# Reading up slots and odd down slots as float32 straight into the weight ring on GpSimd's queue, instead of casting them to memory first

## What was changed

Keys fu and every second fd key (g = 1, 3, 5 of each half) are "direct": 17 slots in each of the four tiles, 68 in all, are read by GpSimd's queue from `wst` (float32) into the ring as bf16. They are never cast to memory, which leaves 39 casts; the casts from number 25 on are issued in one loop ahead of tile 0, each when the slot load 19 cast keys earlier has landed. Direct slots have semaphores of their own. GpSimd issues them in order among its other work: those whose slot is free before F ahead of the `ft` loop (`direct_keys(ti, -1)`), others at the `ft` that frees their slot, the last ones (`direct_keys(ti, NFT)`) ahead of the stores of y.

```diff
+        def is_direct(key):
+            return key[0] == "fu" or (key[0] == "fd" and key[3] % 2 == 1)
         def wtake(*key):
             n = len(wslot)
             wslot[key] = (n % 8, n)
-            wparts[key] = 16 * (n // 8 + 1)
+            lane = (n % 8, is_direct(key))
+            slot_loads[lane] = slot_loads.get(lane, 0) + 1
+            wparts[key] = 16 * slot_loads[lane]
...
+        cast_keys = [key for key in wkeys if key[1] == 0 and whome_of(key) < NCAST and not is_direct(key)]
         def cast(e, n):
+            h = whome_of(cast_keys[n])
             if n >= 2:
                 cast_done(e, n - 2)
-            e.dma_start(out=wcast[n][:, 0:cols], in_=wst[n][:, 0:cols]).then_inc(...)
+            e.dma_start(out=wcast[h], in_=wst[h]).then_inc(...)
...
         def main_sp(e):
+                if is_direct(key):
+                    continue
...
         def main_pool(e):
-            def casts_upto(h):
-                while cast_next[0] < NCAST and 6 + 3 * (cast_next[0] - 25) // 2 <= h:
-                    n = cast_next[0]
-                    w_ready(e, cast_keys[6 + 3 * (n - 25) // 2])
-                    cast(e, n)
-                    cast_next[0] += 1
+            def direct(key):
+                n = wslot[key][1]
+                rows = w_cols(key)
+                name, val = wfree[wkeys[n - 8]]
+                e.wait_ge(S[name], val)
+                e.dma_start(out=WR[n % 8][:, 0:rows], in_=wst[whome_of(key)][:, 0:rows]).then_inc(S["f_in%d" % (n % 8)], 16)
+            def free_at(key):
+                return {"fg": lambda: 2 * key[2] + 1, "fu": lambda: 2 * key[2] + 1, "wu": lambda: 4, "wb": lambda: 14,
+                        "fd": lambda: NFT}.get(key[0], lambda: -1)()
+            def direct_keys(ti, ft):
+                return [key for key in wkeys if key[1] == ti and is_direct(key) and free_at(wkeys[wslot[key][1] - 8]) == ft]
             for ti in range(4):
                 if ti == 0:
-                    casts_upto(home["g1", 3])
+                    for n in range(25, len(cast_keys)):
+                        w_ready(e, cast_keys[n - 19])
+                        cast(e, n)
                 if ti < 2:
                     for key in first_attn(ti + 2)[0:4]:
                         x_load(key)
                 if ti == 2:
                     ...                        # sample loads, then the stores of the last k and v window:
                     e.wait_ge(S["kwin_f"], mk["kwin_last"])
                     e.dma_start(out=kwp_o, in_=kvf2[1][:, 0:128]).then_inc(S["kv_out"], 16)
                     e.dma_start(out=vwp_o, in_=kvf2[1][:, 128:256]).then_inc(S["kv_out"], 16)
...
-                else:
-                    for i in range(4):
-                        row_norm(4 * ti + 4 + i, 0)
-                        row_norm(4 * ti + 4 + i, 1)
-                        if ti == 0:
-                            casts_upto(home["fu", min(10, (5 * i + 7) // 2)] if i < 3 else NCAST)
+                for key in direct_keys(ti, -1):
+                    direct(key)
+                for ft in range(NFT):
+                    if ti < 3 and ft < 20:
+                        i = ft // 5
+                        if ft % 5 == 3:
+                            row_norm(4 * ti + 4 + i, 0)
+                        elif ft % 5 == 4:
+                            row_norm(4 * ti + 4 + i, 1)
+                    for key in direct_keys(ti, ft):
+                        direct(key)
...
+                for key in direct_keys(ti, NFT):
+                    direct(key)
                 for (g0, rows, j) in tsubs(ti):
                     e.wait_ge(S["yn"], mk["yn", ti, j])      # store of y, then the next residual
```

More of the change, by code:

```diff
@@ L187, in build @@
         whome("wb", 0); whome("wb", 1); whome("tt", 0); whome("wd", 0); whome("tt", 1); whome("wd", 1)
+        def is_direct(key):
+            return key[0] == "fu" or (key[0] == "fd" and key[3] % 2 == 1)
+        slot_loads = {}
         def wtake(*key):
@@ L866, in pro_pe @@
             return P
+        cast_keys = [key for key in wkeys if key[1] == 0 and whome_of(key) < NCAST and not is_direct(key)]
+        cast_no = {key: n for n, key in enumerate(cast_keys)}
         def cast_done(e, n):
@@ L871, in cast @@
         def cast(e, n):
-            cols = 1024 if n in (home["fd", 0, 5], home["fd", 1, 5]) else 2048
+            h = whome_of(cast_keys[n])
             if n >= 2:
                 cast_done(e, n - 2)
-            e.dma_start(out=wcast[n][:, 0:cols], in_=wst[n][:, 0:cols]).then_inc(S["cast%d" % (n % 8)], 16)
+            e.dma_start(out=wcast[h], in_=wst[h]).then_inc(S["cast%d" % (n % 8)], 16)
         CAST_IN = {0: 2, 2: 11, 3: 16}
@@ L935, in pro_pool @@
             e.memset(Rtab[:, :, 0], 0.0).then_inc(S["table"], 1)
-        sem("xsm_in", "x1_first", *["x1_in%d" % j for j in range(5)], *["y_out%d" % j for j in range(5)], *["w_in%d" % i for i in range(8)], "const2_in",
+        sem("xsm_in", "x1_first", *["x1_in%d" % j for j in range(5)], *["y_out%d" % j for j in range(5)], *["w_in%d" % i for i in range(8)], *["f_in%d" % i for i in range(8)], "const2_in",
             "init", "st_one", "sq1", "rms1", "rin", "xn2", "xT1", "qkc", "rope", "kwin_f", "qT", "kslot", "mx", "exp", "den", "pn", "pt", "attn",
@@ L1198, in main_sp @@
                     e.dma_start(out=him_o, in_=CARI).then_inc(S["h_out"], 16)
+                if is_direct(key):
+                    continue
                 h = whome_of(key)
-                if key[1] == 0 and h < NCAST:
-                    cast_done(e, h)
+                if key in cast_no:
+                    cast_done(e, cast_no[key])
                 elif key == ("tt", 0, 0):
@@ L1211, in w_ready @@
             slot, n = wslot[key]
-            e.wait_ge(S["w_in%d" % slot], wparts[key])
+            e.wait_ge(S["%s%d" % ("f_in" if is_direct(key) else "w_in", slot)], wparts[key])
             return WR[slot]
@@ L1233, in main_pool @@
                     cast(e, n)
-            cast_keys = [key for key in wkeys if key[1] == 0 and whome_of(key) < NCAST]
-            def casts_upto(h):
-                while cast_next[0] < NCAST and 6 + 3 * (cast_next[0] - 25) // 2 <= h:
-                    n = cast_next[0]
-                    w_ready(e, cast_keys[6 + 3 * (n - 25) // 2])
-                    cast(e, n)
-                    cast_next[0] += 1
-            cast_next = [25]
+            def direct(key):
[9 more added lines that the diff above has]
+                return [key for key in wkeys if key[1] == ti and is_direct(key) and free_at(wkeys[wslot[key][1] - 8]) == ft]
             def residual(ti, j):
@@ L1254, in main_pool @@
                         x_load(key)
-                if ti == 0:
-                    casts_upto(home["fg", 1])
                 if ti == 2:
@@ L1272, in main_pool @@
                     residual(3, 4)
-                else:
-                    for i in range(4):
-                        row_norm(4 * ti + 4 + i, 0)
-                        row_norm(4 * ti + 4 + i, 1)
-                        if ti == 0:
-                            casts_upto(home["fu", min(10, (5 * i + 7) // 2)] if i < 3 else NCAST)
+                for key in direct_keys(ti, -1):
[9 more added lines that the diff above has]
+                        direct(key)
+                    if ft % 5 == 4 and ft < 20:
                         if (ti, i) == (2, 1):
```

## The program it belongs to

```python
def hybrid_layer(x, ...):
    h = rms_norm(x, norm1_g)
    proj = h @ w_in                        # 1024 -> q | k | v | u | gates
    attn_out = attend(q, k, v, sinks)      # window 128, 8 heads of 64, 2 kv heads
    ssm_out = s5_branch(u, ...)            # complex diagonal scan, GELU, GLU with w_glu
    merged = (sigmoid(gates[..., :1024]) * (attn_out @ w_branch_attn)
              + sigmoid(gates[..., 1024:]) * (ssm_out @ w_branch_ssm))
    x = x + merged @ w_out
    h2 = rms_norm(x, norm2_g)
    return x + (silu(h2 @ w_ffn_gate) * (h2 @ w_ffn_up)) @ w_ffn_down   # 1024 -> 2816 -> 1024
# y = rms_norm(layer(x), norm_f_g); also the k/v windows and the states
```

## Where the time went without the edit

| | before |
|---|---|
| median of 3 runs (lowest, highest) | 1281.33 us (1271.61, 1385.37) |
| profiled execution: time / span of slowest core | 1273.81 us / 1272.3 us |
| spans of the eight cores | 1260.3 to 1272.3 us |
| PE busy, DVE busy, ACT busy, POOL busy | 80%, 55%, 39%, 15% |
| queue q1 (hardware), queue q0 (GpSimd's, casts among it): share of 16 DMA engines | 38.2%, 24.1% |
| `wcast<-wst` casts: count, median from issue to landing | 54 of 512 KB, 10.9 us |
| `arena<-wcast` slot loads: count, median | 238 of 512 KB, 5.4 us |

### Its profile

One profiled execution on the slowest core, in us unless ns is written; L12 is line 12 of the kernel. 1 busy time (PEld: TensorE's weight loads), 2 busy tenths in 40 slices (PEclk: granted clock), 3 DMA queues, 4 the chain that ended last, 5 costly groups with the idle time before them and its releaser, 6 DMA issues.

```text
span 1272.3 us, 23162 instructions; the slowest of 8 cores (1260.3 to 1272.3 us)
## 1 busy us (share of the span) xinstructions
PE 1021.9 (80%) x7218; PEld 583.4 (46%) x7294; DVE 699.6 (55%) x1356; ACT 491.2 (39%) x1022; POOL 195.7 (15%) x208
## 2 busy tenths in 40 slices
PE   2576533378999995899999898699999879779994
PEld 1245521143565442445654443266454448458842
DVE  5845566744544674456546765354457755344433
ACT  4576213443445410454554116254442243332201
POOL 0543382310111110010111101011111001000000
PEclk9787855579999997889999899899999889889998
DMA  8799955599998999675344556463543347134421
GB/s 225 150 202 154 180 110 180 133 162 179 234 220 184 160 179 187 198 245 197 127 133 159 164 191 203 147 133 121 159 139 102 114 170 245 57 115 151 130 87 69
DMA packets 61429, 203.37 MB, mean 160 GB/s; under 512 B 17488, under 2 KB 18928, under 8 KB 60288
## 3 DMA queue, kind: packets, MB, share of 16 engines
q1 hardware_dynamic: 49568, 150.45, 38.2%
q0 software_dynamic: 11744, 51.44, 24.1%
HBM read 220.52 MB, written 43.19 MB: 207 GB/s over the span
## 4 chain that ended last, share of the span: by engine, by line
PE 54%; DMA 15%; DVE 13%; issue 8%; ACT 4%; POOL 3%; SPq 1%; DVEq 1%; ACTq 0%; POOLq 0%
PE ps L2373 19%; PE ps L2338 10%; PE ps L2423 7%; DMA wcast<-wst 7%; DMA arena<-wcast 6%; PE ps L2351 4%; PE vv L2086 3%; DVE arena L451 3%; PE ps L2407 2%; POOL arena L883 2%; PE vv L2193 2%; DMA arena<-xo 1%; ACT arena L2005 1%; DVE arena L1371 1%; ACT arena L1812 1%
## 5 line engine op out<-in xcount | busy, mean ns | idle before, releaser
L2373 PE MATMUL ps<-arena 128*128 128x512 bf16 (+1 forms) x1726 | 318.0, 344 | 7.8 <-DMA arena<-wcast 4.0
L2373 PEld LDWEIGHTS ps<-arena 128*128 128x128 bf16 x1760 | 172.6, 99 | 140.9 <-issue 18.0
L2338 PE MATMUL ps<-arena 128*128 128x512 bf16 (+1 forms) x788 | 154.9, 352 | 32.6 <-ACT arena L1877 27.4
L2423 PE MATMUL ps<-arena 128*128 128x512 bf16 (+1 forms) x622 | 147.4, 396 | 19.3 <-DMA arena<-wcast 14.7
L2338 PEld LDWEIGHTS ps<-arena 128*128 128x128 bf16 x800 | 80.7, 101 | 101.0 <-issue 44.2
L1595 DVE SCALAR_TENSOR_TENSOR arena<-arena,ps 128x512 f32<-128x512 f32 (+1 forms) x110 | 64.1, 583 | 111.6 <-ACT arena L1930 109.2
L1930 ACT ACTIVATE arena<-ps 128x512 f32<-128x512 f32 (+1 forms) x110 | 56.7, 515 | 170.9 <-PE ps L2373 167.0
L2423 PEld LDWEIGHTS ps<-arena 128*128 128x128 bf16 (+1 forms) x638 | 63.3, 101 | 99.8 <-issue 33.6
L1629 DVE SCALAR_TENSOR_TENSOR arena<-ps,arena 128x512 f32<-128x512 f32 (+1 forms) x92 | 61.5, 687 | 85.3 <-PE ps L2423 68.9
L1221 POOL TENSOR_TENSOR arena<-arena 128x1024 bf16<-128x1024 f32 x32 | 61.4, 1921 | 274.4 <-DVE arena L1384 274.4
L1599 DVE TENSOR_TENSOR arena<-ps,arena 128x512 bf16<-128x512 f32 (+1 forms) x110 | 64.7, 588 | 58.9 <-PE ps L2373 50.1
(11 more groups left out here) (278 smaller groups left out, 1448.9 us busy)
## 6 DMA issues: line engine op xcount, KB each, us to landing
arena<-wcast SPq DMA_DIRECT2D x238, 512.0 KB, 5.4
wcast<-wst POOLq DMA_DIRECT2D x54, 512.0 KB, 10.9
arena<-xo POOLq DMA_DIRECT2D x20, 512.0 KB, 8.4
y<-arena POOLq DMA_DIRECT2D x16, 512.0 KB, 3.0
arena<-xp SPq DMA_DIRECT2D x14, 512.0 KB, 9.5
arena<-xo SPq DMA_DIRECT2D x12, 512.0 KB, 13.9
arena<-w_u SPq DMA_DIRECT2D x1, 2048.0 KB, 12.4
wcast<-arena SPq DMA_DIRECT2D x4, 512.0 KB, 4.8
```

Of the source, the lines that this page charges most:

```text
L2338: ins = e.matmul(ps[:, 0:n], lhsT=w[:, kc, dc], rhs=x[:, kc, c0:c0 + n], start=(kc == 0), stop=(kc == nk - 1))
L2373: ins = e.matmul(ps[:, 0:n], lhsT=w[:, kc, ff * 128:(ff + 1) * 128], rhs=h2T[:, kc, lc:lc + n], start=(kc == 0), stop=(kc == 7))
L2423: ins = e.matmul(ps[0:rows, :], lhsT=hT[:, fgp * 8 + kc, j * 128:j * 128 + rows], rhs=wd[kc // 4][:, kc % 4, :], start=(kc == 0), stop=(kc ...
```

## A guess before measuring

The prediction took casts and slot loads together to bound tile 0, and PE to bound the kernel from tile 1 on. From 1277 us, -24 + 13 + 3 = -8 us gave 1269 us, 8 times in 10 between 1250 and 1292.

## Measured

Run time went up by 1.5%.

| | before | after |
|---|---|---|
| median (lowest, highest) | 1276.79 us of 5 runs (1271.61, 1385.37) | 1298.47 us of 5 runs (1289.91, 1372.23) |
| after / before, 95% interval | | 1.0152 [1.0122, 1.0182] |
| span of the slowest core, profiled execution | 1272.3 us | 1296.9 us |
| queue q1, queue q0: share of 16 DMA engines | 38.2%, 24.1% | 29.3%, 35.5% |

The change makes the kernel slower by 1.5%. Before and after were run again beside each other, so the median of before is not the one that stands ahead of the prediction. In some executions of any of these kernels the cores of a die have a lower clock and the time is some per cent longer; medians, lowest and highest times count them, ratios and their intervals do not, so a ratio need not be the quotient of two medians.

The account below looks back on a forecast made before the run.

Parts of the forecast that it names:

- the gain in tile 0: F and Dn of tile 0: 18.7 us of PE's slot waits go and the clock gives 5, about 24 us gained.
- the loss in tile 2: F of tile 2: first up slot, issued after the window stores, holds PE about 11 us, plus 2 of clock.
- late slots in Dn: Dn of tiles 0 to 2: direct slots freed shortly before use cost 1 us a tile, 3 in all.
- M of tile 0: M of tile 0: the last of the 39 casts issues there, PE's 4.6 us of slot waits stay, no change.
- The rival with slow direct reads: Tile 2 and three Dn stages: direct reads landing in 20 us lose 20 and 54, 1313 us; over 2% slower: 0.15.

## Review

### Why the prediction was wrong, point by point

The prediction was 1269 us (1250 to 1292), with a small gain of 8 us; the kernel took 1298.47 us, 1.5% more than before. Two of its terms held, the gain in tile 0 and the loss in tile 2; a third, late slots in Dn, came out near its size by another path; and M of tile 0, which it put at no change, lost more than all the rest.

**The main cause: 11 casts in M of tile 0 instead of 5, in a stage whose DMA engines were already full.** Casts are the transfers of GpSimd's queue that turn float32 weights into bf16 copies in memory; M is the stage of gates and branch projections. The prediction said that M's 4.6 us of waiting for slots would stay as they were, and put nothing in its sum for M, although it saw that the new loop issues the last casts while M runs. That step failed. M went from 49.7 to 81.6 us and O from 29.0 to 31.7, together +34.6 us, more than the whole loss. PE's waits for slots between the first matmul of M and the first of O went from 4.6 to 33.6 us. In M the GpSimd queue's engine time went from 24.7 to 54.8 us, the slot loads' stayed at 24.5 and 23.4 us, and the sums, 49.2 and 78.2 us, are the length of the stage. The kernel before, with no direct read at all and only its casts packed the same way, took M from 49.7 to 77.5 us and the kernel to 1.0218 of its time. The changed kernel with the casts spread nearly as they had been took M to 45.6 us (45.6 to 50.7 over the cores) and the kernel to 0.9949. With the last 14 casts left out, and their slots loaded from other homes' bf16 copies, M took 43.5 us.

The error in reading was to take PE's wait rows for the measure of what M could bear. Before the change PE waited only 4.6 us for slots in M, but the DMA share of that stretch was 1.00. That is a stage with two limits not far apart: PE was busy 43.0 of 49.7 us, the DMA engines all of it, and with the casts out of the way M took 43.5 us. A small wait says there that the limits are close, not that there is room. Each cast added to it costs its whole engine time: 54.8 - 24.7 = 30.1 us for the six more, about 5 us each, and M grew by 31.9. Six times 5 us on top of the forecast 1269 would have given 1299; that this meets the measured time so well is in part luck, as the other terms' errors cancel.

**F and Dn of tile 0 gain about 24 us: right in sum, partly by luck.** The prediction added 18.7 us of waits (4.0 in F, 14.7 in Dn) and 5 us of clock, which it didn't work out. Measured: 1.8 us in F and 21.7 in Dn, 23.5 together. Dn's clock was 0.85 over 69.5 us before and 1.00 over 48.0 us after, and PE's busy time in it fell from 52.8 to 47.4 us, so the clock gave 5.4. The other 16 us of Dn are waits that went: the 14.7, and 1.6 that an S5 projection had waited for a slot, which the prediction left out. F lost its 4.0 us but now waits 3.9 for softmax rows from GpSimd. Over the eight cores F shows no clear gain (104.3 to 107.4 us before, 104.9 to 106.5 after).

**Tile 2 loses 13 us to GpSimd's order: right in cause, and in size by two misses that cancel.** The prediction had the first up slots of tile 2 read late, because GpSimd issues them behind the stores of the last k and v window. PE waited 8.8 us instead of the 11 forecast, and the lower clock behind the wait cost about 3.6 instead of 2: F of tile 2 took 124.5 us instead of 112.1. At the median of the cores it grew by 9.6 us. Moving two direct reads ahead of the two window stores brought back 112.1 us and 11 us of the kernel's time, which shows the cause. What foretold it was that GpSimd, before the change, was done with issuing the stores at 862.9 us, while F began at 861.1.

**Late slots in Dn of tiles 0 to 2 cost 3 us: about the size by luck, by another path.** The prediction gave each of these three stages 1 us, because two direct slots become free there shortly before their use. No direct slot held Dn in any tile. In tile 1 an ordinary slot load of the S5 weights came 2.8 us late, and the stretch from M to M grew by 5.7 us (5.5 of it in Dn, with a clock of 0.94 instead of 1.00). GpSimd issued the copies of two k and v windows at 731.7 us there, where Dn begins, and not at 708.9 in F, because they now stand behind a direct read that waits for F's last matmuls. That this made the slot late is argued from the order in time and not shown. With the spread casts the copies still stand there; Dn of tile 1 takes 47.8 us on seven cores and 53.6 on the eighth, where PE stood 2.6 us in the same S5 projection. The kernel before, with the copies in F, has 47.8 to 51.7 us there, the longest on a core where PE stood 2.1 us in that projection. So the copies alone don't make it, and the cause of these few us stays open.

**The rival with slow direct reads, 1313 us: wrong in mechanism, though nearer in time.** The prediction's way to a slower kernel was that direct reads land in 20 us, for 20 us in tile 2 and 54 in the Dn stages. Its own terms, -24, +20 and +54 on 1277, give 1327 and not 1313. Direct reads landed in 7.0 us at the median, not 20 and not the 11 that the prediction took from the casts. In F of tile 3, where no cast runs, a direct read took 0.381 x 78 us / 5.01 MB = 5.9 us of the engines for each MB written, 3.1 us a slot, against 0.219 x 78 / 5.24 = 3.3 us per MB, 1.7 us a slot, for a slot load from bf16. In tile 0 the direct way saves the cast; in the other tiles it adds 1.4 us a slot. The DMA engines have room for it in F of tile 3, where they are 61% busy, and in the changed kernel no core's PE waits for a direct read but for the one in tile 2.

Put together, the direct reads are worth having: with the casts spread and tile 2's two reads moved up, the kernel with all 68 of them took 1255.34 us, ratio 0.9886 [0.9857, 0.9914].

### What to carry to other kernels

Ask of the stage that transfers move into how full its shared engines are, not how long the compute engine waits there: here, at a DMA share of 1.00, the transfers moved in cost their whole engine time, however small the wait rows were. When an edit thins out a stream of transfers, count afterwards how many are issued in each stage; here 17 casts fewer in all still meant 6 more in the one stage without room. A load put into an in-order engine's program is as late as the slowest wait ahead of it, so write down for each such load the time of the last wait before it and the time of its first use.

### What was not expected of the hardware

- At most two casts in flight took most of the DMA engines from the slot loads: in M of tile 0 of the changed kernel GpSimd's queue q0 had 67.2% of the engines and the slot loads' queue q1 28.7%. The slot loads took 29.3 us to land there (16.4 before, 4.1 with the last 14 casts left out), the casts 12.1 (11.6 before). q0's packets were also larger, 6.50 MB in 451 against 6.57 MB in 1797. The Trainium skill, page "DMA: Bandwidth & Descriptors", section "Queues, rings and completion order", says that an engine goes round its queues and drains a whole packet before it switches. The trace agrees in direction, the queue of the larger packets having the larger share; no run here changed the packet size alone.
- A cast on its way into SBUF (5.9 us of the engines per MB written, F of tile 3) was cheaper than a cast from memory to memory. In M of tile 0 q0 took 54.8 us for 6.50 MB, and 0.096 x 43.51 = 4.2 us for 1.29 MB with the casts left out: 50.6 us for 5.21 MB, or 9.7 us per MB, though there it also competed with slot loads.
